# Two hybrid layers: gate rows spread over the q/k chunks, decay products of split rows in one pass, mLSTM heads beside the o chunks and the output projection

## The chip, the cores and the metric

One core of a Trainium2 chip runs the kernel. The metric is the device time of one execution in microseconds (us). The engines are TensorE (PE in the profile; PEld is its weight load), VectorE (DVE), ScalarE (ACT), GpSimd (POOL) and SyncE (SP), which issues the DMAs.

## The reference

The program is two blocks of two layers each, for 256 tokens of width 1024 in float32. The first block (retention, stick-breaking attention, a mixture of experts) is untouched. The change lies in the mixer of both layers of the second block:

```python
def hybrid_mixer(hn, w_in, mlstm_conv_w, mlstm_conv_b, mlstm_gate_b, mlstm_head_g, w_out):
    aq, ak, av, mq, mk, mv, mo, gates = jnp.split(hn @ w_in, split_at, axis=-1)
    ...
    q = apply_rotary(heads(aq, ATTN_HEADS))
    k = apply_rotary(heads(ak, ATTN_HEADS))
    v = heads(av, ATTN_HEADS)
    attn = dilated_attention(q, k, v)
    ...
    qk = jax.nn.silu(depthwise_conv_centred(jnp.concatenate([mq, mk], axis=-1), mlstm_conv_w, mlstm_conv_b))
    ...
    g = (gates + mlstm_gate_b).astype(f32).reshape(b, s, 4, MLSTM_HEADS)
    h_fwd = mlstm_direction(q, k, v, g[0], jax.nn.log_sigmoid(g[1]))
    h_bwd = flip(mlstm_direction(flip(q), flip(k), flip(v), flip(g[2]), flip(jax.nn.log_sigmoid(g[3]))))
    hm = h_fwd + h_bwd
    hm = hm * lax.rsqrt(jnp.mean(hm * hm, axis=-1, keepdims=True) + NORM_EPS)
    ...
    mlstm = (hm * mlstm_head_g.astype(f32) * jax.nn.sigmoid(mo.astype(f32))).astype(hn.dtype)
    return jnp.concatenate([attn, mlstm], axis=-1) @ w_out
```

There are 8 attention heads of 64 and 4 mLSTM heads of 128. Each mLSTM direction needs, per head, a matrix exp(dlog - m): the sum of the log forget gates between key and query, plus the key's input gate, minus a running maximum. Each entry of dlog - m is a key's number plus a query's number, so TensorE makes the matrix as a product of a few rows, added to a mask, and ScalarE takes its exponential.

## The kernel before

The kernel writes the program of each engine by hand, in order; engines meet only at semaphores. Every weight chunk (1 MB, 128 x 2048 numbers) passes four hands: SyncE loads it into a ring of 7 slots, ScalarE rounds it into one of 3 slots of `w_high` (`highs`, L1048), VectorE subtracts to get the low part in `ring_low` (`lows`, L1463), and TensorE multiplies in three products (`mm3`: high by high, low by high, high by low, L510, L568, L569). ScalarE may round chunk i once TensorE has begun chunk i - 2. PSUM's 8 banks are 4 `tiles` (banks 4 to 7) and 4 `sums` (banks 0 to 3), each used in turn; a tile's bank comes free when the count `tile_taken` says so.

A hybrid mixer takes its chunks in this order: q, k, v of the attention (`token_tiles`, 2 chunks each), the mLSTM's q/k in 4 feature chunks (`feature_tile`; between them `at_step` runs the attention heads), 2 chunks of the output gate o, 2 chunks of the mLSTM's v, then 4 chunks of the output projection (`down`, with `o_part` between its row blocks k = 0 to 7). I call these the q, k, v, q/k, o, mLSTM v and projection stretches.

The gates go their own way. TensorE makes 16 gate rows (L844 to L846), VectorE copies them (`gateT`), and after the q tile TensorE picks them into 8 rows (L853). Then VectorE, on 8 partitions, adds the bias (L1785), and ScalarE and VectorE in turn take the log-sigmoid (L1269, L1270, L1792), the running sums (L1796, L1797), and the running maxima (L1799, L1800). Then ScalarE makes one pair of rows for each head (L1276). In VectorE's program this all stands between `rotate(0)`, which takes the q tile out of PSUM, and `rotate(1)`, which takes the k tile out (L1768 to L1772).

For each mLSTM head there are five steps: `ml_decays` (PE: mask and two products for each block of keys, L920, L923, L925), `ml_exp` (ACT, L1311), `ml_scores` (PE, L940), `ml_weigh` (DVE, L1856, L1857), `ml_out` (PE, L953), `ml_norm` (DVE, L1864 to L1872). The operands of L923 and L925 are float32, those of the mask product L920 are rounded (fp32r).

Of the kernel before, what the change touches and what calls it, by code (L numbers as in the profile page):

```python
# [25 lines left out]
P = 128  # L26
D = 1024
S = 256
TB = S // P
KT = D // P  # L30
HALF = 512
# [29 lines left out]
CHUNK = 64  # L61

# [37 lines left out]
LAY_MQK = 6  # L100
LAY_MOV = LAY_MQK + 4
LAY_OUT = LAY_MOV + 4
# [72 lines left out]
def program(nc, a, out):  # L175

    with ExitStack() as ctx:
# [21 lines left out]
        gate_pick = sb("gate_pick", 2, 2, 2 * ML_H)  # L199
        pair_rows = sb("pair_rows", 2 + 2 * ML_H)  # L200
# [10 lines left out]
        acted = sb("acted", 2, HALF)  # L211
# [77 lines left out]
        ml_pair = [piece(15872 + at * S, 2, S) for at in (2, 4)] + [acted[:, i, :].rearrange("p (d t) -> p d t", d=2) for i in range(2)]  # L289
# [5 lines left out]
        ml_lhs = row[:, 0, :, :]  # L295
# [42 lines left out]
        floor_ready = sem("floor_ready")  # L338
        pairs_ready = sem("pairs_ready")
        ml_lhs_ready = sem("ml_lhs_ready")  # L340
# [21 lines left out]
        def _(sp):  # L362
# [72 lines left out]
            for l in range(LAYERS):  # L435
# [5 lines left out]
                for g in (1, 0):  # L441
                    for part in range(2):
                        load(a["w2_mvo"][l, g, part])
# [19 lines left out]
        def _(pool):  # L463
# [15 lines left out]
            pool.dma_start(pair_rows[0:2 * ML_H, :], a["c_pair_rows"]).then_inc(consts_in, 16)  # L479
            pool.dma_start(gate_bias[0:2 * ML_H, :, :].rearrange("p a b -> p (a b)"), a["gate_bias"]).then_inc(consts_in, 16)  # L480
# [13 lines left out]
        def _(pe):  # L494
# [94 lines left out]
            def token_tiles(between=None):  # L589

                pair = open_tiles(TB)
                for part in range(2):
                    if part and between is not None:
                        between()
                    w = slot()
                    for kk in range(4):
                        k = 4 * part + kk
                        for b in range(TB):
# [234 lines left out]
            for l in range(LAYERS):  # L833
# [26 lines left out]
                pe.wait_ge(rot_ready, n["rot"].next())  # L860
                transposes(lambda b, d: rot[:, 1, b, d * P:(d + 1) * P], AT_W // P)
# [35 lines left out]
                heads_turned = n["tile"].value  # L897

# [1163 lines left out]
```

## Time and profile before

| | us |
|---|---|
| median of 3 runs | 2494.33 (2492.78 to 2496.36) |
| profiled execution, its time | 2493.17 |
| profiled execution, its span | 2491.4 |
| TensorE busy | 2306.6 |
| VectorE busy | 1715.9 |
| ScalarE busy | 1341.7 |

The times of the profile are counted from the start of the span. The first hybrid layer's mixer begins near 1689 us, the second's near 2090 us. A row of the order of time gives the start, the length, the engine, the line, and in square brackets how long the engine was idle just before and whom it waited for. In the rows of stretches the parts are the busy time (and number of instructions) of each engine, then TensorE's granted clock as a share of its full speed (1.00 is 2.4 GHz, half of it is the lower level of 1.2 GHz), the busy share of the DMA engines and what they moved. Float32 products have two records each in the profile.

### The profile page before, as it was taken

Reading aid. Unit: us, or ns where it says so; the run is one execution under the profiler, and the core shown is the slowest. Engines: PE = TensorE matmul, PEld = TensorE weight load, DVE = VectorE, ACT = ScalarE, POOL = GpSimd, SP = SyncE. Lnnn points to the kernel's source line nnn. Section 1 sums busy time; section 2 is a strip of 40 time slices with the busy share of each in tenths; the row PEclk is TensorE's granted clock in tenths of the full one; section 3 lists DMA queues with packets and bytes.
Section 4 is the critical chain, followed back from the end, with each engine's and each line's share of the span. In section 5 each row is a group of like instructions: output and inputs, shape, how many; then the busy total and the mean of one; then the engine's idle time right before and its main releaser. Section 6 shows DMA issues by size and latency. Waiting matters only on the chain.

```text
span 2491.4 us, 29751 instructions
## 1 busy us (share of the span) xinstructions
PE 2306.6 (93%) x12286; PEld 1842.0 (74%) x12286; DVE 1715.9 (69%) x1765; ACT 1341.7 (54%) x1308; POOL 19.9 (1%) x40
## 2 busy tenths in 40 slices
PE   8988999888899999999999999976998997897998
PEld 7856998866676767676767666654877986686996
DVE  6455454556688888888888888876656865566773
ACT  3433443333476767676767767653445653444662
POOL 2000000000000000000000000000000000000000
PEclk9989999878899999999999999987998999998999
DMA  8524555421599999999998989873323554322551
GB/s 314 186 85 145 177 186 188 153 82 68 209 338 356 339 357 339 356 338 355 339 367 330 376 318 376 320 272 102 106 86 137 185 188 142 113 85 102 186 183 72
DMA packets 99582, 557.89 MB, mean 224 GB/s; under 512 B 8960, under 2 KB 9136, under 8 KB 54128
## 3 DMA queue, kind: packets, MB, share of 16 engines
q1 hardware_dynamic: 96576, 546.41, 59.7%
q0 software_dynamic: 2864, 9.51, 1.1%
q8 instruction: 99, 1.62, 0.3%
q14 instruction: 43, 0.35, 0.1%
HBM read 554.83 MB, written 1.05 MB: 223 GB/s over the span
## 4 chain that ended last, share of the span: by engine, by line
PE 87%; DVE 8%; ACT 3%; issue 1%; DMA 0%; DVEq 0%; SPq 0%; ACTq 0%
PE bank L510 40%; PE bank L569 18%; PE bank L568 18%; DVE ring_r L1463 2%; PE bank L736 1%; ACT w_high L1048 1%; PE bank L750 1%; PE bank L559 1%; PE bank L764 1%; PE bank L873 1%; PE bank L677 1%; PE bank L893 1%; PE bank L953 1%; DVE arena_r L1470 1%; DVE y_tok L1741 0%
## 5 line engine op out<-in xcount | busy, mean ns | idle before, releaser
L1463 DVE TENSOR_TENSOR ring_r<-ring,w_high 128x2048 fp32r<-128x2048 f32 x519 | 1186.9, 2290 | 480.6 <-ACT w_high L1048 479.5
L1048 ACT ACTIVATE w_high<-ring 128x2048 fp32r<-128x2048 f32 x519 | 992.8, 1916 | 486.2 <-PE bank L510 486.0
L569 PE MATMUL bank<-w_high,arena_r 128*96 128x512 f32 (+1 forms) x2088 | 826.1, 396 | 0.0
L510 PE MATMUL bank<-w_high,arena_r 128*96 128x512 f32 (+1 forms) x1736 | 691.8, 398 | 7.7 <-DVE arena_r L1470 5.0
L568 PE MATMUL bank<-ring_r,arena_r 128*96 128x512 f32 (+1 forms) x1736 | 682.3, 393 | 0.0
L569 PEld LDWEIGHTS bank<-w_high,arena_r 128*96 128x96 f32 (+1 forms) x2088 | 358.3, 172 | 128.6
L510 PE MATMUL bank<-xT_r,w_high 128*128 128x256 f32 x1440 | 412.4, 286 | 15.2 <-DVE arena_r L1752 6.0
L510 PE MATMUL bank<-arena_r,w_high 128*128 128x256 f32 x1440 | 412.3, 286 | 0.0
L510 PE MATMUL bank<-xT_r,ring_r 128*128 128x256 f32 x1440 | 409.6, 284 | 0.0
L510 PEld LDWEIGHTS bank<-w_high,arena_r 128*96 128x96 f32 (+1 forms) x1736 | 290.9, 168 | 123.0 <-issue 9.9
L568 PEld LDWEIGHTS bank<-ring_r,arena_r 128*96 128x96 f32 (+1 forms) x1736 | 291.6, 168 | 109.3 <-issue 1.9
L510 PEld LDWEIGHTS bank<-xT_r,w_high 128*128 128x128 f32 x1440 | 277.5, 193 | 17.7 <-DVE arena_r L1752 6.8
L510 PEld LDWEIGHTS bank<-arena_r,w_high 128*128 128x128 f32 x1440 | 277.6, 193 | 0.0
L510 PEld LDWEIGHTS bank<-xT_r,ring_r 128*128 128x128 f32 x1440 | 276.4, 192 | 0.0
L510 PE MATMUL bank<-w_high,xT_r 128*128 128x512 f32 x352 | 143.0, 406 | 27.2 <-DVE y_tok L1768 26.2
L568 PE MATMUL bank<-ring_r,xT_r 128*128 128x512 f32 x352 | 141.4, 402 | 0.0
L1373 ACT ACTIVATE arena<-bank,par 128x256 f32<-128x256 f32 x88 | 44.9, 560 | 106.3 <-PE bank L510 106.3
L510 PEld LDWEIGHTS bank<-w_high,xT_r 128*128 128x128 f32 x352 | 67.7, 192 | 44.8 <-DVE y_tok L1768 27.7
L568 PEld LDWEIGHTS bank<-ring_r,xT_r 128*128 128x128 f32 x352 | 67.7, 192 | 15.1
L1920 DVE SCALAR_TENSOR_TENSOR arena<-bank,par,arena 128x255 f32<-128x255 f32 x88 | 38.4, 478 | 52.9 <-ACT arena L1373 52.9
L1470 DVE TENSOR_TENSOR arena_r<-bank,arena_r 128x384 fp32r<-128x384 f32 (+1 forms) x90 | 50.5, 574 | 25.8 <-ACT arena_r L1156 16.7
L1028 ACT ACTIVATE arena<-bank 128x512 f32<-128x512 f32 x40 | 23.3, 598 | 66.5 <-PE bank L510 27.8
(273 smaller groups left out, 1457.4 us busy)
## 6 DMA issues: line engine op xcount, KB each, us to landing
ring<-in_moe_up SPq DMA_DIRECT2D x224, 1024.0 KB, 4.8
ring<-in_moe_w_out SPq DMA_DIRECT2D x112, 1024.0 KB, 5.0
ring<-in_w_up SPq DMA_DIRECT2D x44, 1024.0 KB, 4.8
ring<-in_ffn_up SPq DMA_DIRECT2D x22, 1024.0 KB, 4.7
ring<-in_w_down SPq DMA_DIRECT2D x22, 1024.0 KB, 4.9
ring<-in_ret_vg SPq DMA_DIRECT2D x16, 1024.0 KB, 4.8
ring<-in_w_attn SPq DMA_DIRECT2D x12, 1024.0 KB, 4.9
ring<-in_ffn_w_out SPq DMA_DIRECT2D x11, 1024.0 KB, 4.9
```

Source lines behind the costliest of these rows:

```text
L510: ins = nc.tensor.matmul(*args, **kw)
L559: last = nc.tensor.transpose(four[d // 2][:, o:o + P], t[:, b, d * P:(d + 1) * P], ident[:])
L568: nc.tensor.matmul(o, xh, wl, start=False, stop=False)
L569: return nc.tensor.matmul(o, xl, wh, start=False, stop=stop)
L677: nc.tensor.matmul(bank[:, 0:S], k[:, 0:P], q, start=True, stop=False, skip_group_check=True)
L736: last = nc.tensor.matmul(bank[:, q * CAP:(q + 1) * CAP], x_tok[:, b, f * P:(f + 1) * P], choice[:, i, b, :], start=(b == 0), stop=(b == T ...
L750: nc.tensor.matmul(acc[2 * b + h][:], choiceT[0:CAP, i, b, :], rows_e[0:CAP, h * HALF:(h + 1) * HALF], start=True, stop=True).then_inc(flo ...
L1048: nc.scalar.activation(w_high[:, i % HIGHS, :], ring[:, i % SLOTS * SLOT:(i % SLOTS + 1) * SLOT], ACT.Copy)\
L1373: last = nc.scalar.activation(fconv[:, j % 2, i, :], bank[:, i * S:(i + 1) * S], ACT.Identity, bias=parL[:, PAR_FTAP_B + f:PAR_FTAP_B + f ...
L1463: tt(ring_low[:, at], ring[:, at], w_high[:, i % HIGHS, :].bitcast(F32), ALU.subtract)\
L1470: tt(low.rearrange("p k j -> p (k j)"), bank[:, 0:width], high.bitcast(F32).rearrange("p k j -> p (k j)"), ALU.subtract).then_inc(flow.til ...
L1920: last = stt(c[:, i, 1:S], bank[:, i * S:i * S + S - 1], parL[:, w:w + 1], c[:, i, 1:S], ALU.mult, ALU.add)
```

## The change

Four parts, in both hybrid layers.

1. TensorE runs the q, k and v tiles back to back, then the turns of both rotated tiles, then the gate picks. The picks give 16 rows in place of 8.
2. VectorE's and ScalarE's gate steps move behind both rotations and are spread over the q/k stretch: log-sigmoid and sums in its first chunk (`gate_sums`), maxima in the first, the copy of rounded rows in the second (`gate_rows`), the pairs in the third (`gate_pairs`), the floors in the fourth.
3. The decay products take rows that are split into a rounded part and a rest (16 rows in place of 8), with both operands in fp32r.
4. The mLSTM's v chunks now come before the o chunks. `ml_scores` and `ml_decays` of the heads stand inside the o tile (`beside_o`), `ml_out(3)` inside the projection, and the last four blocks of the projection's operand are made in two halves (`ml_scale`, `ml_roots`, one bank each at k = 3 and 5).

```diff
-                token_tiles()
-                pe.wait_ge(flow.tile_taken, n["tile"].value - TB)
+                gate_tile = n["tile"].value
+                for _ in range(3):
+                    token_tiles()
+                for i in range(2):
+                    pe.wait_ge(rot_ready, n["rot"].next())
+                    transposes(lambda b, d: rot[:, i, b, d * P:(d + 1) * P], AT_W // P)
+                heads_turned = n["tile"].value
+                pe.wait_ge(flow.tile_taken, gate_tile)
                 for kind in range(2):
                     bank = open_tile()
                     for d in range(2):
-                        last = nc.tensor.matmul(bank[0:2 * ML_H, d * S:(d + 1) * S], gate_pick[0:16, kind, d, :], gateT[0:16, :],
+                        last = nc.tensor.matmul(bank[0:ROWS, d * S:(d + 1) * S], gate_pick[0:16, kind, d, :], gateT[0:16, :],
                                                 start=True, stop=True)
                     last.then_inc(flow.tile_ready, 1)
-                token_tiles()
-                pe.wait_ge(rot_ready, n["rot"].next())
-                transposes(lambda b, d: rot[:, 0, b, d * P:(d + 1) * P], AT_W // P)
-                token_tiles()
-                pe.wait_ge(rot_ready, n["rot"].next())
-                transposes(lambda b, d: rot[:, 1, b, d * P:(d + 1) * P], AT_W // P)
...
-                        nc.tensor.matmul(bank[:, 0:S], keys[kb], ml_pair[h][0:2 * ML_H, kb, :], start=False, stop=False,
+                        nc.tensor.matmul(bank[:, 0:S], keys[kb], ml_pair[h][0:ROWS, kb, :], start=False, stop=False,
...
+                def beside_o(i):
+                    if i == 1:
+                        ml_scores(0)
+                        ml_decays(1)
+                    if i == 2:
+                        ml_scores(1)
+                        ml_decays(2)
+                    if i == 3:
+                        ml_decays(3)
+                        ml_out(0)
 
                 for j in range(4):
                     feature_tile(lambda: at_step(2 * j))
                     at_step(2 * j + 1)
-                token_tiles(lambda: at_step(AT_H))
+                    if j == 2:
+                        ml_floors()
+                token_tiles(lambda i: at_step(AT_H) if i == 2 else None)
+                v_tiles = n["tile"].value
                 at_step(AT_H + 1)
-                token_tiles(lambda: ml_decays(0))
-                ml_scores(0)
...
+                ml_decays(0)
+                token_tiles(beside_o)
                 ml_scores(2)
+                ml_scores(3)
                 ml_out(1)
-                ml_decays(3)
-                ml_scores(3)
+                ml_out(2)
+                pe.wait_ge(ml_o_taken, 2 * (ml0 + 2))
                 transposes(lambda b, d: o_tok[:, b, d * P:(d + 1) * P], KT // 2)
                 at_turned = n["tile"].value
-                ml_out(2)
-                ml_out(3)
...
-                    if k == KT // 2:
+                    if k == 2:
+                        ml_out(3)
+                    if k in (3, 5):
+                        if k == 3:
+                            pe.wait_ge(ml_o_taken, 2 * (ml0 + ML_H))
                         pe.wait_ge(mixed_ready, n["mixed"].next())
-                        transposes(lambda b, d: o_tok[:, b, AT_W + d * P:AT_W + (d + 1) * P], KT // 2)
+                        transposes(lambda b, d: o_tok[:, b, AT_W + (k - 3 + d) * P:AT_W + (k - 2 + d) * P], 2)
+                    if k in (4, 6):
                         all_taken()
```

The pairs after the change, made first by VectorE (its `gate_pairs`, with the low parts of the split rows added) and then by ScalarE (the second `gate_pairs`, one copy for each head):

```python
                def gate_pairs():
                    ...
                    step(ts(li, high[:, 0, :, :], of(0), of(1), ALU.mult, ALU.add))
                    stt(ml_lhs[0:ROWS], lw, of(2), li, ALU.mult, ALU.add).then_inc(ml_lhs_ready, 1)
                    vec.wait_ge(ml_lhs_ready, l + 1)
                    step(ts(li, high[:, 1, :, :], of(3), of(4), ALU.mult, ALU.add))
                    stt(lw, mx, of(5), li, ALU.mult, ALU.add).then_inc(pair_base_ready, 1)
...
                def gate_pairs():
                    act.wait_ge(pair_base_ready, l + 1)
                    for h in range(ML_H):
                        nc.scalar.activation(ml_pair[h][0:ROWS, :, :].rearrange("p d t -> p (d t)"),
                                             row[0:ROWS, 2, :, :].rearrange("p d t -> p (d t)"), ACT.Copy,
                                             scale=pair_rows[0:ROWS, 6 + h:7 + h]).then_inc(pairs_ready, 1)
```

VectorE's program of a hybrid layer, where the k tile (`rotate(1)`) is taken out, before the change (scans are printed as SCALAR_TENSOR_TENSOR with `ones_row` or on 8x256):

```order
L1789 SCALAR_TENSOR_TENSOR arena<-arena 8x512
L1463 TENSOR_TENSOR ring_r<-ring,w_high 128x2048
L1792 SCALAR_TENSOR_TENSOR arena<-arena 8x512
L1796 SCALAR_TENSOR_TENSOR arena<-ones_row,arena 8x256
L1797 SCALAR_TENSOR_TENSOR arena<-ones_row,arena 8x256
L1798 TENSOR_TENSOR arena<-arena 8x512
L1799 SCALAR_TENSOR_TENSOR arena<-arena 8x256
L1800 SCALAR_TENSOR_TENSOR arena<-arena 8x256
L1801 TENSOR_SCALAR arena<-arena,pair_rows 8x512
L1802 SCALAR_TENSOR_TENSOR arena<-arena 8x512
L1463 TENSOR_TENSOR ring_r<-ring,w_high 128x2048
L1768 TENSOR_TENSOR y_tok<-bank,rope 128x8x32 x4
```

All of it stands ahead of the last row, the rotation of the k tile.

After the change, from the lows that follow `rotate(0)` on:

```order
L1506 TENSOR_TENSOR ring_r<-ring,w_high 128x2048 x2
L1811 TENSOR_TENSOR y_tok<-bank,rope 128x8x32 x4
L1814 TENSOR_TENSOR arena<-y_tok 128x8x32
L1815 TENSOR_TENSOR arena<-y_tok 128x8x32
L1811 TENSOR_TENSOR y_tok<-bank,rope 128x8x32 x4
L1814 TENSOR_TENSOR arena<-y_tok 128x8x32
L1815 TENSOR_TENSOR arena<-y_tok 128x8x32
L1506 TENSOR_TENSOR ring_r<-ring,w_high 128x2048 x2
L1833 TENSOR_SCALAR arena<-bank,gate_bias 16x256 x4
L1837 SCALAR_TENSOR_TENSOR arena<-arena 16x512
L1506 TENSOR_TENSOR ring_r<-ring,w_high 128x2048
L1870 TENSOR_REDUCE neg_max<-bank 128x2
```

Both rotations are now done, and two more lows, before the first gate step (L1833).

And the eight rows that follow on VectorE:

```order
L1841 SCALAR_TENSOR_TENSOR arena<-arena 16x512
L1843 SCALAR_TENSOR_TENSOR arena<-ones_row,arena 16x256
L1844 SCALAR_TENSOR_TENSOR arena<-ones_row,arena 16x256
L1845 TENSOR_TENSOR arena<-arena 16x512
L1870 TENSOR_REDUCE neg_max<-bank 128x2
L1848 SCALAR_TENSOR_TENSOR arena<-arena 16x256
L1849 SCALAR_TENSOR_TENSOR arena<-arena 16x256
L1850 SCALAR_TENSOR_TENSOR arena<-arena 16x512
```

The twelve gate steps that stood ahead of the k tile's rotation (L1768) now stand behind it, and behind them come the row maxima of the attention scores (L1870), between which the sums and the running maxima are set.

TensorE's program at the first heads of the mLSTM, before the change (L940 is `ml_scores`, L969 the floors, L953 `ml_out`):

```order
L940 MATMUL bank<-arena 128x256 x2
L969 MATMUL bank<-ident,arena 128x4 x4
L920 MATMUL bank<-ml_mask_r,ident_r 128x384
L923 MATMUL bank<-arena 128x256
L925 MATMUL bank<-arena 128x128
L920 MATMUL bank<-ml_mask_r,ident_r 128x384
L923 MATMUL bank<-arena 128x256
L925 MATMUL bank<-arena 128x128
L940 MATMUL bank<-arena 128x256 x2
L953 MATMUL bank<-arena,y_tok 128x129 x6
L920 MATMUL bank<-ml_mask_r,ident_r 128x384
```

Each head's decays stand next to another head's scores and outputs, with no product of a weight chunk between.

After it, inside the o tile (L519, L577, L578 are the three products of a weight chunk, L956 is `ml_scores`, L927 the mask):

```order
L577 MATMUL bank<-ring_r,xT_r 128x512
L578 MATMUL bank<-w_high,arena_r 128x512
L956 MATMUL bank<-arena 128x256 x2
L927 MATMUL bank<-ml_mask_r,ident_r 128x384
L930 MATMUL bank<-arena_r 128x256
L932 MATMUL bank<-arena_r 128x128
L927 MATMUL bank<-ml_mask_r,ident_r 128x384
L930 MATMUL bank<-arena_r 128x256
L932 MATMUL bank<-arena_r 128x128
L519 MATMUL bank<-w_high,xT_r 128x512
L577 MATMUL bank<-ring_r,xT_r 128x512
```

The same products stood behind both tiles in a row; now each head's stands between products of weight chunks, with 12 or more of them before the next head.

## Rows read from the trace of the kernel before

**Rows 1.** The page of the profile: span, busy engines, shares of the ending chain.
```profile
span 2491.4 us, 29751 instructions
...
PE 2306.6 (93%) x12286; PEld 1842.0 (74%) x12286; DVE 1715.9 (69%) x1765; ACT 1341.7 (54%) x1308; POOL 19.9 (1%) x40
...
PE 87%; DVE 8%; ACT 3%; issue 1%; DMA 0%; DVEq 0%; SPq 0%; ACTq 0%
```

**Rows 2.** Busy time by stretch, first hybrid mixer; then clock, DMA share, GB/s.
```profile
1714.73:1725.93 11.20, 11.20 (x48) 9.08 (x49) 7.88 (x12) 3.07 (x3) 0.00 (x0) 1.00 0.55 189
1725.93:1739.61 13.68, 1.04 (x9) 0.79 (x7) 8.21 (x16) 5.26 (x7) 0.00 (x0) 0.67 0.00 0
1739.61:1753.20 13.59, 13.59 (x50) 10.88 (x51) 5.33 (x4) 5.38 (x5) 0.00 (x0) 0.83 0.44 154
1753.20:1754.07 0.87, 0.87 (x10) 0.87 (x9) 0.00 (x0) 0.84 (x2) 0.00 (x0) 1.00 0.00 0
1754.07:1798.62 44.55, 44.55 (x317) 38.56 (x317) 28.30 (x52) 19.80 (x32) 0.00 (x0) 1.00 0.28 96
1812.01:1852.13 40.12, 35.59 (x165) 28.78 (x165) 20.37 (x49) 15.51 (x26) 0.00 (x0) 0.89 0.14 53
1852.13:1877.60 25.47, 23.83 (x105) 19.11 (x103) 15.37 (x28) 11.79 (x20) 0.00 (x0) 0.97 0.45 165
```

**Rows 3.** TensorE's waits, 1683 to 1900 us: total, times, longest.
```profile
PE bank L510 <- DVE y_tok L1768: 13.9, 2, 12.6
```

**Rows 4.** TensorE's waits, 2090 to 2310 us, the second hybrid mixer.
```profile
PE bank L510 <- DVE y_tok L1768: 12.3, 2, 11.1
```

**Rows 5.** VectorE in order of time, 1715 to 1746 us.
```profile
1723.23 0.67 DVE L1792 SCALAR_TENSOR_TENSOR arena<-arena 8x512 f32<-8x512 f32 x1
...
1727.71 0.67 DVE L1802 SCALAR_TENSOR_TENSOR arena<-arena 8x512 f32<-8x512 f32 x1
1733.69 2.29 DVE L1463 TENSOR_TENSOR ring_r<-ring,w_high 128x2048 fp32r<-128x2048 f32 x1 [5.31 <-ACT w_high L1048]
```

**Rows 6.** ScalarE in order of time, 1678 to 1735 us.
```profile
1728.95 1.50 ACT L1276 ACTIVATE arena<-arena,pair_rows 8x512 f32<-8x512 f32 x2
```

**Rows 7.** TensorE in order of time, 1695 to 1702 us.
```profile
1700.06 0.28 PE L845 MATMUL bank<-arena_r,g_high 128*16 128x256 f32 x1
1700.18 0.28 PE L846 MATMUL bank<-xT_r,g_low 128*16 128x256 f32 x1
```

**Rows 8.** TensorE in order of time, 1796 to 1856 us.
```profile
1817.45 0.34 PE L920 MATMUL bank<-ml_mask_r,ident_r 128*128 128x384 f32 x1
1817.72 0.69 PE L923 MATMUL bank<-arena 8*128 8x256 f32 x2
1818.26 0.38 PE L925 MATMUL bank<-arena 8*128 8x128 f32 x2
1818.57 0.45 PE L920 MATMUL bank<-ml_mask_r,ident_r 128*128 128x384 f32 x1
...
1849.62 2.51 PE L953 MATMUL bank<-arena 128*128 128x129 f32 x12 [3.60 <-DVE arena_r L1470]
```

**Rows 9.** TensorE in order of time, 1783 to 1797 us.
```profile
1791.29 0.66 PE L883 MATMUL bank<-ident,arena 128*128 128x128 f32 x4
```

**Rows 10.** ScalarE in order of time, 1734 to 1880 us.
```profile
1787.00 0.60 ACT L1306 ACTIVATE arena<-bank 128x512 f32<-128x512 f32 x1
...
1812.40 1.28 ACT L1341 ACT_TABLE_LOAD   x1
1813.70 1.92 ACT L1048 ACTIVATE w_high<-ring 128x2048 fp32r<-128x2048 f32 x1
...
1846.77 0.31 ACT L1320 ACTIVATE junk<-arena 128x128 f32<-128x128 f32 x1
...
1848.08 1.08 ACT L1056 ACTIVATE arena_r<-bank 128x512 fp32r<-128x512 f32 x2
```

**Rows 11.** VectorE in order of time, 1844 to 1852 us.
```profile
1848.78 1.29 DVE L1470 TENSOR_TENSOR arena_r<-bank,arena_r 128x512 fp32r<-128x512 f32 x2 [1.00 <-ACT arena_r L1056]
```

More of the change, by code:

```diff
@@ L440, in _ @@
                     load(a["w2_mqk"][l, j])
-                for g in (1, 0):
+                for g in range(2):
                     for part in range(2):
@@ L592, in token_tiles @@
                 for part in range(2):
-                    if part and between is not None:
-                        between()
                     w = slot()
@@ L597, in token_tiles @@
                         k = 4 * part + kk
+                        if between is not None and k and kk % 2 == 0:
+                            between(k // 2)
                         for b in range(TB):
@@ L1312, in ml_exp, with gate_exps, gate_rows @@
                     last.then_inc(d_exp, 1)
+                def gate_exps():
+                    act.wait_ge(forget_in, n["forget"].next())
+                    r = row[0:ROWS, 4, :, :].rearrange("p d t -> p (d t)")
+                    step(nc.scalar.activation(r, r, ACT.Exp))
+                    nc.scalar.activation(r, r, ACT.Ln, bias=1.0).then_inc(forget_log, 1)
+                def gate_rows():
+                    act.wait_ge(rows_ready, n["rows"].next())
+                    nc.scalar.activation(row_high[0:ROWS].rearrange("p i d t -> p (i d t)"),
+                                         row[0:ROWS, 2:4, :, :].rearrange("p i d t -> p (i d t)"), ACT.Copy).then_inc(row_high_ready, 1)
+                    r = row[0:ROWS, 4, :, :].rearrange("p d t -> p (d t)")
+                    nc.scalar.activation(r, r, ACT.Exp).then_inc(floor_ready, 1)
+                def gate_pairs():
+                    act.wait_ge(pair_base_ready, l + 1)
+                    for h in range(ML_H):
+                        nc.scalar.activation(ml_pair[h][0:ROWS, :, :].rearrange("p d t -> p (d t)"),
+                                             row[0:ROWS, 2, :, :].rearrange("p d t -> p (d t)"), ACT.Copy,
+                                             scale=pair_rows[0:ROWS, 6 + h:7 + h]).then_inc(pairs_ready, 1)
                 def ml_squares(h0, h1):
-                    act.wait_ge(flow.tile_taken, n["tile"].value)
+                    act.wait_ge(ml_o_taken, 2 * (ml0 + h1))
                     for h in range(h0, h1):
@@ L1332, in _ @@
                     at_exp(2 * j + 1)
+                    if j == 1:
+                        gate_rows()
+                    if j == 2:
+                        gate_pairs()
+                        n["tile"].next()
                     at_take(2 * j)
-                highs(base + LAY_MOV + 3)
+                highs(base + LAY_MVO + 3)
                 at_take(AT_H - 1)
@@ L1779, in _ @@
                 rotate(0)
-                li, lf, lw, mx, tmp = [row[0:2 * ML_H, i, :, :] for i in range(5)]
+                lows(base + LAY_MQK)
+                rotate(1)
+                lows(base + LAY_MQK + 2)
+                skip(TB + 4)
+                hand_over()
+                li, lf, lw, mx, tmp = [row[0:ROWS, i, :, :] for i in range(5)]
                 for kind, dst in ((0, li), (1, lf)):
@@ L1806, in _, with gate_sums @@
-                lows(base + LAY_MQK + 2)
-                skip(2 + TB + 2)
+                def gate_sums():
+                    vec.wait_ge(forget_log, n["flog"].next())
+                    step(stt(lf, lf, 0.0, tmp, ALU.min, ALU.subtract))
+                    one = ones_row[0:ROWS, :]
+                    scan(tmp[:, 0, :], one, lf[:, 0, :], 0.0, ALU.mult, ALU.add)
+                    step(scan(tmp[:, 1, ::-1], one, lf[:, 1, ::-1], 0.0, ALU.mult, ALU.add))
+                    step(tt(lw, li, tmp, ALU.subtract))
```

223 lines of the change are left out of this document (114 added, 109 removed).

## The prediction

> **What bounds the kernel now.** I read the page first: TensorE is busy 93% of the span, and the chain that ended last is 87% TensorE, 8% VectorE, 3% ScalarE, 0% DMA [rows 1]. So a change pays where it shortens TensorE's program or fills TensorE's idle time. Then I read the table of stretches of the first hybrid mixer, and TensorE's waits beside it [rows 2 to 4].
>
> The k tile is what an undisturbed token tile costs: 11.20 us, all of it busy, at clock 1.00. Right behind it TensorE does 1.04 us of work in 13.68 us. The v tile that follows takes 13.59 us at clock 0.83, so it pays 13.59 - 11.20 = 2.4 us for the lower level of the clock after the idle time [rows 2]. The waits name what was late: VectorE's rotation, L1768, in two waits of 13.9 us together, of which one is 12.6 us [rows 3]; in the second layer 12.3 us [rows 4]. The order of time on VectorE tells why. The gate steps L1792 to L1802 run from 1723.23 to 1728.38, then VectorE waits 5.31 us for ScalarE's rounded chunk, which stands behind ScalarE's own gate work (two pair copies 1.50 us), and only at 1735.98 (1733.69 + 2.29) can the k tile be rotated [rows 5, 6]. That is a detour over small rows on 8 partitions, and TensorE waits at its end.
>
> The second loss is at the mixer's end. From 1812.01 to 1852.13 TensorE is busy 35.59 of 40.12 us, so 4.5 us are idle, and the clock is 0.89; in the projection behind it 0.97 [rows 2]. The largest wait is 3.60 us, before L953, for the low part of the projection's operand [rows 8].
>
> **Part 1, gates behind the rotations.** The wait for L1768 is for banks. After the change VectorE takes the q tile while TensorE computes k (11.2 us against 3.6 us from a rotation's start to both banks free, 1735.98 to the v tile's start at 1739.61 [rows 2, 5]), and the k tile while TensorE computes v. Chunks keep pace: one takes TensorE 11.20/2 = 5.6 us, ScalarE 1.92 and VectorE 2.29 us [rows 2, 5, 10]. The picks cost the same as before, since the columns streamed stay 256. So both waits go: 13.9 us, and 2.4 us of slow clock with them. What is late next: the turn of the k tile needs the v tile's banks, which ScalarE copies in 1.2 us while TensorE turns q (0.87 us [rows 2]); I leave 0.3 us of wait inside the rounding.
>
> What it costs in the q/k stretch: TensorE is busy all 44.55 us there, VectorE 28.30, ScalarE 19.80 [rows 2], so 16 us of VectorE and 25 of ScalarE are free. The gate steps fill 5.2 us of VectorE [rows 5], plus two more steps of 0.67 for the split. They fit in sum, but engines work in order. Sums and maxima (first chunk) delay the next score maximum by about 1.1 us, and TensorE uses its exponential over 2 us after it is made, so nothing shows. The tight place is the third chunk. VectorE makes the pair rows (4 x 0.67 = 2.7 us) after a score maximum that ended one exponential ahead of 1787.00, near 1786.25 by estimate, ScalarE then four pair copies (2 x 1.50, less overlap, 2.9 us), and only then the copy L1306 (0.60 us), which before ran at 1787.00 [rows 5, 6, 10]. That gives 1786.25 + 2.7 + 2.9 + 0.6 = 1792.5. TensorE wants it for the turn L883 at 1791.29 [rows 9], or 1791.7 as the floors now stand ahead. So TensorE waits 0.8 to 1.1 us there, and about 0.4 us one step later, since VectorE is then 2 us late for the next maximum. I take 1.5 us.
>
> **Part 2, decay products in one pass.** Per block of keys there is now 0.27 (mask), 0.54 (256 columns, two records) and 0.31 us (128 columns): 1.12 us from mask to mask [rows 8]. For rounded operands the nearest row is the gate product, 256 columns at 0.12 us from start to start [rows 7]. So the 256-column product falls from 0.54 to 0.12. No row has a rounded product of 128 columns: below it is half of 0.12, 0.06; above it stays at 0.31. I take 0.15, nearer to the former, as it has the same kind of operands. That saves 0.42 + 0.16 = 0.58 us, 8 times a layer: 4.6 us (3.4 to 5.4). The contraction over 16 rows instead of 8 costs nothing that a row shows: over 128 rows 256 columns cost the same 0.12.
>
> **Part 3, heads beside the o tile and the projection.** This removes the 4.5 us idle. The time at the lower clock level in 1812 to 1852 is 2 x 0.11 x 40.12 = 8.8 us, worth at most 4.4 us of work, and in the projection 2 x 0.03 x 25.47 = 1.5, worth 0.8: together 5.2 us [rows 2]. It brings two waits back. First, the turns of the attention's half stand behind the normalisation of head 1, which needs `ml_out(1)` and lasts about 2.5 us on VectorE, of which `ml_out(2)` covers most: 0.6 us. Second, ahead of the projection come, behind that normalisation, ScalarE's squares (1846.77 to 1848.08, 1.3 us), a root (under 0.31, the row of one square), the first rounding and the low parts of two banks (0.6 + 0.65 + 0.65): 3.5 us, of which the turns cover 0.87 [rows 2, 10, 11]. So TensorE waits 2.7 us. In the present kernel 3.60 us of wait is there, and after it TensorE's first products are slow, so I expect a stretch at the lower clock again, worth 1.8 us (0 to 2.4, the v tile's price). Within the projection the normalisation of head 3 ends just as block k = 2 does; 0.1 us.
>
> The Trainium skill ("ScalarE: Activation LUTs", section "What ACT_TABLE_LOAD costs") says that a switch of table set costs about 1.28 us of load and some 1.38 us of drain beside it. Here a load of 1.28 us starts at 1812.40 and the next activation at 1813.70 [rows 10], so no drain shows. By the page the exponentials of head 0, behind the exponential's table load, would come 1.4 us later, and as they have only 0.5 us in hand in my schedule, TensorE would wait 0.9 us a layer; the sum would be 1.8 us longer.
>
> **Sum, first layer.** Removed: 13.9 + 2.4 + 4.6 + 4.5 + 5.2 = 30.6 us. Added: 1.5 + 0.6 + 2.7 + 1.8 = 6.6 us. Net 24.0 us. The second layer's waits are 13.9 - 12.3 = 1.6 us smaller: 22.4 us. Together 46.4 us. The profiled execution took 2493.17 us, so 2446.8; it lay 1.2 us below the median of the runs (2494.33), within their scatter. I say 2447.
>
> **Rivals.** (a) The gate work does not fit: the 7.9 us (5.2 + 2.7) on VectorE and the 5.8 us (two exponential steps of 0.6, the row copy, floors, pairs) on ScalarE reach TensorE up to half. For it: VectorE's free 16 us lie in pieces between its waits for TensorE. Against it: the attention's steps use a result one chunk half after it is made. Price: 6.9 - 1.5 = 5.4 us a layer, 2458. (b) Rounded narrow products are no faster, because the mask's and weights' loads bound them: 9.2 us come back, 2456. (c) The stall moves to the v tile, if the chunk's rounding or the banks are late there: half of the 16.3 us a layer stays, 2463 to 2465. Against it: 5.6 us a chunk against 4.2 us for both roundings, and VectorE has 11 us for the k rotation (3.6 us and a last write) with 2 x 2.29. (d) Slower than before: the heads beside the o tile form one chain, decays, exponential, the next decays, and a chunk's two roundings (1.92 + 2.29 = 4.2 us) stand between them on ScalarE and VectorE. If each of the eight places where a head now stands between weight products waits for such a pair, 8 x 4.2 = 34 us a layer are added, more than the 24 gained; it decides from the sixth place on. Then 2513. Against it: each place has 5.6 us of weight products behind it, and my schedule has each exponential ready. (e) The skill's table drain: 2449, beside the forecast.
>
> **How the numbers follow.** Forecast 0.60, own range 2438 to 2454: low, no slow clock behind the wait (-3.6), no wait in the third chunk (-3), the narrow product at its lower bound (-1.6); high, that product unchanged (+2.5), full v-tile price (+1.2) and two more waits of 1 us a layer. (a) 0.15, (b) 0.06, (c) 0.07, (d) 0.05, (e) 0.05; 0.02 for no effect at all. The range that leaves out (d), the last 0.02 and most of (c) is 2438 to 2462. A measurement of this kernel tells 0.2%, 5 us, from no change. Faster 0.92, same 0.02, slower 0.06.
>
> **What would show it.** In the new profile: no wait of TensorE over 1 us between the q tile and the first q/k chunk, and the three tiles at clock 1.00 in some 34 us; the q/k stretch at 45 to 47 us, with a wait of about 1 us before a turn in its fourth chunk; decays of 0.5 to 0.6 us from mask to mask; the o tile without idle time; one wait of 2 to 3 us before the projection and a clock under 1.00 behind it. Wrong would be the forecast if ScalarE's rounding shows as what ends TensorE's waits in the o tile, or if the q/k stretch grows by over 4 us.

## The result, and the profile after

The changed kernel takes 2435.1 us, median of 4 runs (2433.22 to 2439.37), beside 2493.56 us for the kernel before, median of 4 (2492.11 to 2496.36). The ratio is 0.9767, with a 95% interval of 0.975 to 0.9784: faster, by some 58 us where 47 were forecast. The time lies just below the range's low end of 2438. The profiled execution took 2434.72 us; its span is 58.5 us shorter than that of before.

The page of the changed kernel, which answers to [rows 1]:

```profile
span 2432.9 us, 29703 instructions
...
PE 2279.9 (94%) x12254; PEld 1826.0 (75%) x12254; DVE 1720.2 (71%) x1773; ACT 1342.3 (55%) x1312; POOL 19.9 (1%) x40
...
PE 88%; DVE 7%; ACT 3%; issue 2%; DMA 0%; DVEq 0%; SPq 0%; ACTq 0%
```

TensorE's busy time fell by 26.7 us, so less than half of the gain is busy time that became shorter (cheaper decay products, a higher clock, and the tensors' places, below); the rest, 31.8 us, is idle time that went. The busy time of VectorE grew by only 4.3 us (it has eight more instructions, and the gate steps run over 16 partitions).

The stretches of the first hybrid mixer, which answer to [rows 2]: the q, k and v tiles, turns and picks, the four q/k chunks, the mLSTM's v tile with the last attention heads, the o tile with the mLSTM heads, the attention half's turn with the wait behind it, the projection.

```profile
1697.33:1708.50 11.17, 11.17 (x50) 9.00 (x49) 5.47 (x5) 3.83 (x2) 0.00 (x0) 1.00 0.54 188
1708.50:1719.70 11.20, 11.20 (x49) 9.00 (x48) 8.94 (x15) 3.84 (x2) 0.00 (x0) 1.00 0.55 189
1719.70:1730.92 11.22, 11.22 (x49) 8.95 (x48) 8.47 (x13) 4.25 (x3) 0.00 (x0) 1.00 0.51 187
1730.92:1734.59 3.67, 3.67 (x26) 2.33 (x24) 0.69 (x2) 2.75 (x6) 0.00 (x0) 1.00 0.00 0
1734.59:1779.23 44.64, 44.29 (x312) 38.10 (x312) 35.10 (x64) 23.51 (x36) 0.00 (x0) 1.00 0.27 95
1779.23:1793.55 14.32, 14.32 (x79) 12.14 (x78) 11.71 (x27) 9.65 (x16) 0.00 (x0) 1.00 0.44 146
1793.55:1818.86 25.31, 24.80 (x126) 19.71 (x125) 14.88 (x33) 13.72 (x19) 0.00 (x0) 1.00 0.22 84
1818.86:1822.57 3.71, 1.10 (x9) 0.89 (x9) 2.50 (x5) 2.53 (x11) 0.00 (x0) 1.00 0.00 0
1822.57:1848.36 25.79, 25.79 (x116) 21.18 (x116) 18.43 (x39) 11.64 (x20) 0.00 (x0) 0.93 0.47 163
```

From the q tile to the first q/k chunk TensorE now has no idle time, and every stretch up to the projection stands at clock 1.00. Only the projection is below it.

TensorE's waits from 1683 to 1860 us in the changed kernel (us in total, times, longest), beside [rows 3]. The two waits of L568 are for the normalised tokens at the mixer's two ends, and the one of L853 stands ahead of the gate products, as 3.35 us of it did before the change:

```profile
PE bank L568 <- DVE y_tok L1771: 29.0, 2, 21.8
PE bank L853 <- DVE arena_r L1795: 3.3, 1, 3.3
PE bank L519 <- issue: 2.6, 1, 2.6
PE bank L557 <- DVE arena L1941: 0.5, 1, 0.5
PE bank L892 <- ACT arena L1316: 0.4, 2, 0.2
```

The 13.9 us are gone. The other three are those that the prediction named, in their places: the turn in the third chunk (L892), the turn behind a head's normalisation (L557), and the start of the projection (L519).

To account for all of the 58.5 us I cut both traces at the first turn of each mixer and each feed-forward part (the start of L559 before, L568 after). The lengths in us:

| | up to mixer 1 | mixer 1 | FFN 1 | mixer 2 | FFN 2 and end |
|---|---|---|---|---|---|
| before | 1688.94 | 196.08 | 204.58 | 195.18 | 206.62 |
| after | 1685.98 | 169.70 | 203.11 | 169.36 | 204.80 |
| difference | -2.96 | -26.38 | -1.47 | -25.82 | -1.82 |

The mixers give 52.2 us. The other 6.3 us come from parts in which the change touches no instruction. That is what the prediction did not have at all.

### The profile page after: what moved, and what is told of

Its sections match the earlier page's. It is cut to its first block, busy times and chain, and to the rows that moved or that the text cites. A ratio compares the mean times of both kernels' runs of the same rounds, so it can differ in the third digit from the quotient of the medians.

```text
span 2432.9 us, 29703 instructions
## 1 busy us (share of the span) xinstructions
PE 2279.9 (94%) x12254; PEld 1826.0 (75%) x12254; DVE 1720.2 (71%) x1773; ACT 1342.3 (55%) x1312; POOL 19.9 (1%) x40
## 4 chain that ended last, share of the span: by engine, by line
PE 88%; DVE 7%; ACT 3%; issue 2%; DMA 0%; DVEq 0%; SPq 0%; ACTq 0%
PE bank L519 40%; PE bank L578 19%; PE bank L577 19%; PE bank L745 1%; DVE ring_r L1506 1%; PE bank L759 1%; ACT w_high L1073 1%; PE bank L568 1%; PE bank L773 1%; PE bank L557 1%; PE bank L686 1%; PE bank L882 1%; DVE y_tok L1784 0%; DVE stats L1483 0%; DVE arena_r L1795 0%
## 5 line engine op out<-in xcount | busy, mean ns | idle before, releaser
L578 PE MATMUL bank<-w_high,arena_r 128*96 128x512 f32 (+1 forms) x2088 | 823.0, 394 | 0.0
L519 PE MATMUL bank<-w_high,arena_r 128*96 128x512 f32 (+1 forms) x1736 | 690.2, 398 | 9.6 <-issue 5.2
L577 PE MATMUL bank<-ring_r,arena_r 128*96 128x512 f32 (+1 forms) x1736 | 680.9, 392 | 0.0
L578 PEld LDWEIGHTS bank<-w_high,arena_r 128*96 128x96 f32 (+1 forms) x2088 | 357.0, 171 | 126.2
L519 PE MATMUL bank<-xT_r,w_high 128*128 128x256 f32 x1440 | 408.1, 283 | 15.6 <-DVE arena_r L1795 6.1
L519 PE MATMUL bank<-arena_r,w_high 128*128 128x256 f32 x1440 | 414.8, 288 | 0.0
L519 PE MATMUL bank<-xT_r,ring_r 128*128 128x256 f32 x1440 | 407.1, 283 | 0.0
L519 PEld LDWEIGHTS bank<-w_high,arena_r 128*96 128x96 f32 (+1 forms) x1736 | 291.2, 168 | 122.6 <-issue 15.6
L577 PEld LDWEIGHTS bank<-ring_r,arena_r 128*96 128x96 f32 (+1 forms) x1736 | 291.7, 168 | 107.0 <-issue 1.9
L519 PEld LDWEIGHTS bank<-xT_r,w_high 128*128 128x128 f32 x1440 | 275.9, 192 | 18.9 <-issue 7.0
L519 PEld LDWEIGHTS bank<-arena_r,w_high 128*128 128x128 f32 x1440 | 275.8, 192 | 0.0
L519 PEld LDWEIGHTS bank<-xT_r,ring_r 128*128 128x128 f32 x1440 | 275.2, 191 | 0.0
L519 PE MATMUL bank<-w_high,xT_r 128*128 128x512 f32 x352 | 140.0, 398 | 1.0 <-DVE arena_r L1619 1.0
L577 PE MATMUL bank<-ring_r,xT_r 128*128 128x512 f32 x352 | 138.6, 394 | 0.0
L519 PEld LDWEIGHTS bank<-w_high,xT_r 128*128 128x128 f32 x352 | 66.0, 188 | 16.7 <-DVE arena_r L1619 1.2
L577 PEld LDWEIGHTS bank<-ring_r,xT_r 128*128 128x128 f32 x352 | 66.1, 188 | 15.5
L568 PE MATMUL bank<-ident,y_tok 128*128 128x128 f32 x64 | 14.6, 423 | 44.4 <-DVE y_tok L1771 44.4
```

The lines of the kernel that those rows point to most:

```text
L519: ins = nc.tensor.matmul(*args, **kw)
L568: last = nc.tensor.transpose(four[d // 2][:, o:o + P], t[:, b, d * P:(d + 1) * P], ident[:])
L577: nc.tensor.matmul(o, xh, wl, start=False, stop=False)
L578: return nc.tensor.matmul(o, xl, wh, start=False, stop=stop)
```

## What took time from the untouched parts: the place of the tensors

The diff also changes one tensor's size: `gate_pick` holds 2 x 2 x 16 numbers in place of 2 x 2 x 8, 128 bytes more in each partition. Every tensor declared behind it, `arena` and `arena_r` among them, moves by 128 bytes. The theory: TensorE's products depend on where their operand lies, and it is this that shortens the untouched parts. The rival: the extra 6 us are scatter of the upstream parts between executions, or DMAs that fall otherwise. Two kernels tell them apart, the old program with the new places and the new program with the old places.

```diff
 # pad128: the kernel before
+        sb("pad", 32)
```

> The kernel before, with an unused tensor of 32 numbers (128 bytes a partition) behind gate_pick, so that every later tensor lies where it lies in the changed kernel. No instruction changes. Theory L (layout): the start to start time of the products in down (weights from arena_r) falls from 0.232 to 0.227 us, and with some 1270 such products the time falls by about 7 us, to 2486 to 2488. Rival T (timing): the 6.3 us that the changed kernel gained outside the two mixers come from another phase of the clock level or from chance, then the time stays at 2493.6 within 2 and the spacing at 0.232.

Measured: 2485.17 us (2483.93 to 2486.65, 5 runs), ratio 0.9958, interval 0.9945 to 0.9972. An unused tensor makes the kernel before 0.4% faster.

```diff
 # after_old_layout: the changed kernel
-        gate_pick = sb("gate_pick", 2, 2, ROWS)
+        sb("hole", 32)
...
+        gate_pick = sb("gate_pick", 2, 2, ROWS)
```

> The changed kernel, with gate_pick moved behind all other tensors and a hole of its old size left in its place, so that the other tensors lie as before. Theory L: down's products start every 0.232 us again and the time is 2441 to 2443. Rival T: 2435 within 2, spacing 0.227.

Measured: 2441.78 us (2439.11 to 2444.13, 5 runs), ratio 0.9785, interval 0.9772 to 0.9798. The span is 2440.0 us, 7.1 us over that of the changed kernel, and 5.2 of these lie outside the mixers: its parts are 1688.86, 170.17, 203.71, 170.74 and 206.49 us. So the effect shows from both sides, and some 7 us of the changed kernel's gain by spans, 6.7 by medians, are put down to the places and not to the schedule. The size is less sure than the effect: by the ratios (0.9785 against 0.9767) it is 4.5 us, and these two intervals overlap, while the padded kernel's excludes 1. Nor does the first part tell much in a single trace: with the same places as the changed kernel's 1685.98 us it took 1684.23 us in one version below (`high_first`) and 1690.05 us in another (`heads_after_o`).

The rows say where it acts. Products of the first feed-forward part (1895 to 2085 us) in the kernel before, by form: busy time, mean ns of one.

```profile
L568 PE MATMUL bank<-ring_r,arena_r 128*128 128x512 f32 x88 | 34.7, 395 | 0.0
L569 PE MATMUL bank<-w_high,arena_r 128*128 128x512 f32 x88 | 34.7, 395 | 0.0
L510 PE MATMUL bank<-w_high,arena_r 128*128 128x512 f32 x88 | 34.7, 394 | 0.0
```

The same lines with the pad of 128 bytes (the line numbers are one higher):

```profile
L511 PE MATMUL bank<-w_high,arena_r 128*128 128x512 f32 x88 | 34.2, 389 | 0.0
L570 PE MATMUL bank<-w_high,arena_r 128*128 128x512 f32 x88 | 34.2, 389 | 0.0
L569 PE MATMUL bank<-ring_r,arena_r 128*128 128x512 f32 x88 | 34.2, 389 | 0.0
```

On average these 264 products are 5 to 6 ns shorter. In the changed kernel with the old places they are as long as before:

```profile
L578 PE MATMUL bank<-ring_r,arena_r 128*128 128x512 f32 x88 | 34.7, 395 | 0.0
```

In the changed kernel itself this line (there L577) has 389 ns. A product's length in the trace overlaps the next one; their distance is read from two starts, in the last feed-forward part of the kernel before:

```profile
2439.75 0.39 PE L510 MATMUL bank<-w_high,arena_r 128*128 128x512 f32 x1
...
2442.78 0.40 PE L568 MATMUL bank<-ring_r,arena_r 128*128 128x512 f32 x1
```

and in the padded one:

```profile
2439.78 0.39 PE L569 MATMUL bank<-ring_r,arena_r 128*128 128x512 f32 x1
...
2442.73 0.39 PE L570 MATMUL bank<-w_high,arena_r 128*128 128x512 f32 x1
```

Thirteen products apart in both: 3.03/13 = 0.233 us against 2.95/13 = 0.227 us, at the same clock of 1.00. The Trainium skill ("TensorE: Matmul & The Clock Gate", section "Step-by-step: what each phase is for") has a matmul take as many cycles as columns are streamed; by it I estimate 512/2.4 GHz = 0.213 us. The trace lies above that in both layouts, and by a different amount in each.

Is it a matter of the 128 bytes, or of any other place? Two more pads of the kernel before, `sb("pad", 16)` and `sb("pad", 64)`, 64 and 256 bytes.

> The kernel before with an unused tensor of 64 bytes a partition behind gate_pick: the arena begins at byte 152896 of a partition (64 above a multiple of 256), where the kernel before has 152832 (a multiple of 256) and pad128 152960 (128 above). If any other place helps, 2485 to 2488 and 0.227 us from product to product in down; if only the distance of 128 helps, 2493 to 2495 and 0.232.

> The same with 256 bytes: the arena begins at 153088, a multiple of 256 again. If the place within 256 bytes counts, as before: 2493 to 2495 and 0.232 us. If pad128 was faster because some tensor simply lies further back, 2485 to 2488 and 0.227.

Measured: 64 bytes give 2480.36 us (2475.62 to 2480.8, 4 runs), ratio 0.9945 (0.993 to 0.996). 256 bytes give 2493.35 us (2491.54 to 2497.23, 10 runs), ratio 1.0002 (0.9992 to 1.0011). So a shift by itself does nothing, and of the four places tried the two that lie a multiple of 256 bytes apart give the same time. With 64 bytes the three lines are not alike:

```profile
L511 PE MATMUL bank<-w_high,arena_r 128*128 128x512 f32 x88 | 34.7, 394 | 0.0
L570 PE MATMUL bank<-w_high,arena_r 128*128 128x512 f32 x88 | 34.5, 392 | 0.0
L569 PE MATMUL bank<-ring_r,arena_r 128*128 128x512 f32 x88 | 34.1, 388 | 0.0
```

Here only one of the three gained all of the 6 ns, and yet the kernel as a whole gains at least as much as with 128 bytes (the two intervals overlap). The other kinds of product explain that. I averaged the distance from start to start for each kind over each trace, slow ones left out, and multiplied the difference by their number. TensorE's products come out 7.4 us shorter with 128 bytes, 11.1 us with 64 and 0.2 us with 256; in the changed kernel they are 6.9 us shorter, and with the old places 0.4 us longer. Each padded kernel's gain by this sum lies within its measured interval, and the 7.2 us between the changed kernel's two layouts meet the 7.1 us of their spans, so the rate of the products is enough to explain the effect. Not every kind gains: the 256-column products that stream `arena_r` go from 0.120 to 0.122 us with 128 bytes.

In the three lines above, `w_high` and `ring_r` are streamed (512 columns), and both are declared ahead of `gate_pick`, so they do not move. Only the 128 x 128 operand from `arena_r`, which is loaded ahead of each product, moves. There it is the place of the loaded operand that counts. By what mechanism stays open.

## Taking the schedule apart

**The gate work in one block.** The prediction's rival (a) was that the gate work does not fit beside the q/k chunks. Here all gate steps stand behind the picks, none between the chunks; the rotations stay ahead of them.

```diff
 # gates_together: VectorE's program (ScalarE's likewise)
+                gate_sums()
+                gate_maxima()
+                gate_pairs()
...
-                    if j == 0:
-                        gate_sums()
...
-                    if j == 0:
-                        gate_maxima()
-                    if j == 2:
-                        gate_pairs()
```

> The changed kernel with the gate steps of VectorE and ScalarE not spread: all of them stand in one block behind the picks, ahead of the first q/k chunk. Theory S: the spreading matters, as the block takes 5.2 + 2.7 us of VectorE and about 5.5 us of ScalarE in turn, some 13 us, of which the first half of a q/k chunk and its scores cover 4.4; TensorE waits 6 to 9 us at the first turns of the attention, 2449 to 2455. Rival R: only the rotations had to come first, and the attention's steps have enough in hand: 2435 to 2438.

Measured: 2460.1 us (2458.84 to 2461.92, 4 runs), ratio 0.9858 (0.9843 to 0.9873), 25.0 us over the changed kernel. TensorE's waits, from 1683 to 1870 us, have one line that is new:

```profile
PE bank L892 <- ACT arena L1308: 10.5, 1, 10.5
```

VectorE in order of time in this kernel, between 1733 and 1757 us, shows the path to it:

```profile
1733.90 1.66 DVE L1831 TENSOR_SCALAR arena<-bank,gate_bias 16x256 f32<-16x256 f32 x4 [3.85 <-PE bank L868]
...
1745.37 0.74 DVE L1861 SCALAR_TENSOR_TENSOR arena<-arena,pair_rows 16x512 f32<-16x512 f32 x1
1750.53 2.29 DVE L1504 TENSOR_TENSOR ring_r<-ring,w_high 128x2048 fp32r<-128x2048 f32 x1 [4.42 <-ACT w_high L1073]
1752.73 1.28 DVE L1871 TENSOR_REDUCE neg_max<-bank 128x2 f32<-128x512 f32 x2
```

Gates from 1733.90 to 1746.11, then ScalarE's four pair copies, its rounding of a chunk, the low part, and only then the first score maxima and the exponential, for which TensorE's turn at 1754.35 waits. That is 20.4 us in a row from 1733.90, and TensorE had 9.2 us of work for them (1734.6 to 1743.8). This is the detour of [rows 5, 6] in another place. The mixers last 182.75 and 182.50 us, 13.1 us over the changed kernel each: 10.5 us of wait and 2.6 us that I put down to the clock, which is 0.91 from 1734.60 to 1790.00. So of the 16.5 us that the changed kernel gains between the q tile and q/k, the move behind the rotations alone would keep 3.4 by these figures, and the spreading keeps the rest.

**The heads behind the o tile.** The steps of `beside_o` all run behind the whole o tile; the rest of part 3 stays.

```diff
 # heads_after_o: TensorE's program
-                token_tiles(beside_o)
+                token_tiles()
+                for i in range(1, 4):
+                    beside_o(i)
```

> The changed kernel with the o tile whole, and scores, decays and ml_out(0), which stood inside it, right behind it. The work is the same. Theory H: the placing inside the tile hides the exponentials between the decays and keeps the clock up; now waits of 2 to 3 us a layer and a lower clock over the small products cost 4 to 6 us a layer, 2443 to 2447. Rival W: only the order of v ahead of o counts, the exponentials are hidden by scores anyway: 2435 to 2438.

Measured: 2442.84 us (2438.45 to 2447.64, 4 runs), ratio 0.9784 (0.9769 to 0.9799). That interval overlaps the changed kernel's, so the time alone does not tell them apart; by the two traces the mixers are 174.75 and 173.69 us, 5.0 and 4.3 longer. (This trace is of the slowest of the four executions, and 4.1 us of its surplus lie ahead of the first mixer, which this change does not touch.) Little of it is wait. TensorE in order of time in this kernel:

```profile
1813.84 0.44 PE L927 MATMUL bank<-ml_mask_r,ident_r 128*128 128x384 f32 x1
...
1815.61 0.45 PE L927 MATMUL bank<-ml_mask_r,ident_r 128*128 128x384 f32 x1 [0.96 <-ACT arena L1323]
1815.98 0.58 PE L930 MATMUL bank<-acted_r,arena_r 16*128 16x256 f32 x1
...
1816.60 0.69 PE L927 MATMUL bank<-ml_mask_r,ident_r 128*128 128x384 f32 x1
```

One wait of 0.96 us for a head's exponential, and behind it the mask product lasts 0.69 us where it lasted 0.44: the lower clock. The stretch from 1797.50 to 1823.00 is at clock 0.87, where the changed kernel's (1793.55 to 1818.86) is at 1.00. Over the first mixer the records of the clock have 24.6 us at the lower level against 16.1, and 8.5 us more at half the rate cost up to 4.2 us. So I read the gain of the o chunks as cover for short waits, and through it the clock.

**Float32 rows for the decays.** Part 2 undone: the 16 split rows stay, but they are kept as float32.

```diff
 # f32_decays: the changed kernel
-        row_r = piece(15872, 5, 2, S, of=arena_r)
+        row_r = piece(15872, 5, 2, S)
...
-        ml_pair += [acted_r[:, i * HALF:(i + 1) * HALF].rearrange("p (d t) -> p d t", d=2) for i in range(2)]
+        ml_pair += [acted[:, i, :].rearrange("p (d t) -> p d t", d=2) for i in range(2)]
```

> The changed kernel with the operands of the decay products (16 rows, split as before) in float32 instead of fp32r. Everything else stands as it is. Theory P: all of these products lie on TensorE's path, mask to mask goes from 0.72 to about 1.12 us, 8 times a layer, so 6.4 us more in both layers, 2441 to 2442.5. Rival N: the products of a head lie where TensorE would wait for an exponential anyway: 2435 to 2437.

Measured: 2446.34 us (2444.76 to 2447.87, 4 runs), ratio 0.9806 (0.9791 to 0.9821), 5.6 us a layer over the changed kernel, more than any theory here had. TensorE in order of time in the changed kernel, one block of keys:

```profile
1793.55 0.42 PE L927 MATMUL bank<-ml_mask_r,ident_r 128*128 128x384 f32 x1
1793.90 0.38 PE L930 MATMUL bank<-arena_r 16*128 16x256 f32 x1
1794.12 0.22 PE L932 MATMUL bank<-arena_r 16*128 16x128 f32 x1
1794.27 0.44 PE L927 MATMUL bank<-ml_mask_r,ident_r 128*128 128x384 f32 x1
```

and with float32 rows:

```profile
1793.63 0.42 PE L927 MATMUL bank<-ml_mask_r,ident_r 128*128 128x384 f32 x1
1793.98 0.69 PE L930 MATMUL bank<-arena 16*128 16x256 f32 x2
1794.52 0.38 PE L932 MATMUL bank<-arena 16*128 16x128 f32 x2
1794.83 0.45 PE L927 MATMUL bank<-ml_mask_r,ident_r 128*128 128x384 f32 x1
```

From mask to mask 0.72 against 1.20 us, 0.48 us in 8 blocks: 3.8 us a layer. By the traces the mixers are 6.4 and 6.2 us longer, and the records of the clock have 22.5 us at the lower level in the first mixer where the changed kernel has 16.1; 6.4 us more at half the rate cost up to 3.2 us. The products and the clock together, up to 7.0 us, are enough for the difference.

**The projection's first operand earlier.** What is left before the projection is 2.6 us. In the changed kernel ScalarE makes the mLSTM half's squares and root (1818.84 to 1820.45) while the turned attention half waits for its rounding, which starts at 1820.36. This version takes the rounding first.

```diff
 # high_first: ScalarE's program
+                high_tiles(o_high[:, 0:KT // 2, :], 2)
...
-                high_tiles(o_high[:, 0:KT // 2, :], 2)
```

> The changed kernel with ScalarE's two roundings of the attention half ahead of the squares and the root of mLSTM heads 0 and 1. Theory C (chain): the 2.6 us that TensorE waits ahead of the projection are ScalarE's chain behind head 1's normalisation; the wait falls to about 1.3 us, and if the clock then stays at its upper level the time falls by 1.5 to 3 us a layer, 2429 to 2432.5. Rival B (bank): what counts is VectorE's low parts behind its ml_weigh(3), or the later std of heads 0 and 1 holds up block 3 of the projection: 2435 within 1.5.

Measured: 2430.26 us (2429.22 to 2432.74, 5 runs), ratio 0.9746 (0.9732 to 0.9759). TensorE in order of time in this kernel, and ScalarE:

```profile
1820.03 0.47 PE L519 MATMUL bank<-w_high,arena_r 128*128 128x512 f32 x1 [1.83 <-issue]
```

```profile
1817.80 1.08 ACT L1081 ACTIVATE arena_r<-bank 128x512 fp32r<-128x512 f32 x2 [3.68 <-PE bank L557]
```

The wait falls from 2.61 to 1.83 us, 0.8 us a layer; the slow products behind it stay. The medians differ by 4.8 us, which is more than the traces of the mixers show (0.8 and 2.4 us), and the intervals just overlap. That the wait fell is shown. How much of the 4.8 us it is worth is not.

**Both kinds of gain together.** The last version has the rounding first and, behind `gate_pick`, a pad of 48 numbers (192 bytes), which puts them, within 256 bytes, where the pad of 64 bytes had put them in the kernel before.

```diff
 # high_first_192: high_first
+        sb("pad", 48)
```

> The changed kernel with the high parts ahead of the squares (2430.3 us before), and an unused tensor of 48 numbers behind gate_pick: arena and every tensor behind it move by 192 bytes, from byte 152960 to 153152, which lies 64 bytes behind a multiple of 256, as arena lay in the kernel before with 64 bytes added. If the place within 256 bytes sets the product's time and that of 64 is the best: the kernel before gained 4.8 us from 128 to 64 (2485.2 to 2480.4), so 2425 to 2427. If only being off a multiple of 256 counts: 2430, within 2. If the gain of 64 bytes was scatter of that run, or depends on another tensor's place: 2430 or above.

Measured: 2428.17 us (2422.62 to 2428.76, 5 runs), ratio 0.9736 (0.972 to 0.9752). It is the lowest of all, by 2.1 us, but its interval overlaps that of the version without the pad, so the time does not show that 64 is better than 128 bytes for this program.

## Why the prediction was partly wrong

**What held.** The wait for the k tile's rotation went and nothing took its place: from the q tile to the first q/k chunk 53.77 us became 37.26, so -16.5 where -16.3 stood in the sum. The k and v tiles run at clock 1.00, in 11.20 and 11.22 us. In the stretch from the end of q/k to the projection 53.51 us became 43.34, -10.2, where the prediction's terms give the same (4.6 + 4.5 + 4.4 removed, 0.6 + 2.7 added). That they meet so closely is in part luck: the decays gave less than their part of it (below), and before the change the projection's first product started at 1851.78, 0.35 us ahead of the bound in [rows 2], so from first product to first product it is 9.8 us. The two waits that were to come came as forecast: 0.5 us for 0.6 at the turn, 2.6 us for 2.7 ahead of the projection, with slow products behind:

```profile
1822.57 0.47 PE L519 MATMUL bank<-w_high,arena_r 128*128 128x512 f32 x1 [2.61 <-issue]
...
1823.63 0.63 PE L577 MATMUL bank<-ring_r,arena_r 128*128 128x512 f32 x1
1824.06 0.63 PE L578 MATMUL bank<-w_high,arena_r 128*128 128x512 f32 x1
```

Seven of them stand 0.43 us apart, which costs 1.4 us of the 1.8 taken for the clock. The table drain of rival (e) doesn't show. ScalarE in order of time in the changed kernel:

```profile
1792.34 1.28 ACT L1381 ACT_TABLE_LOAD   x1
1793.64 1.91 ACT L1073 ACTIVATE w_high<-ring 128x2048 fp32r<-128x2048 f32 x1
```

The next activation starts 1.30 us after the load, as before the change, and TensorE's only wait for a head's work in the o tile and behind it is the 0.5 us. With the 1.38 us of drain that the Trainium skill ("ScalarE: Activation LUTs", section "What ACT_TABLE_LOAD costs") adds to the load it would have started at 1795.0, by my estimate (1792.34 + 1.28 + 1.38); the trace does not agree.

**What failed: a cost of nothing outside the mixers.** The sum was made over the two mixers alone, and so held the rest of the program, 2100 us, to be unchanged. It is 6.3 us shorter by the traces, and the two versions with exchanged places put this down to `gate_pick`, which moved the tensors. The diff showed the resized tensor; I counted the columns that it streams and not where it pushes what is declared behind it. With the old places the kernel takes 2441.8 us, within the prediction's range.

**What failed: the second layer's discount.** I took 1.6 us off because TensorE's wait is that much shorter there [rows 3, 4]. But there the k tile itself ran slower in the kernel before:

```profile
2114.80:2127.60 12.80, 12.78 (x48) 10.22 (x49) 9.43 (x15) 3.06 (x3) 0.00 (x0) 0.87 0.47 164
```

It lasts 12.80 us against 11.20 in the first layer [rows 2]. VectorE's detour begins with the q tile's end and does not look at the k tile, so a slower k tile only takes time from the wait: from the q tile's end to the first product of the v tile it is 28.02 us in both layers (1711.59 to 1739.61, 2111.69 to 2139.71). The change gives both back: the second mixer gained 25.8 us, not 22.4.

**What was mis-sized.** The third chunk: 1.5 us of wait was taken, 0.4 is there, and the q/k stretch took 44.64 us against 44.55. VectorE's four steps took 2.65 us for 2.7 and ScalarE's copies 2.47 for 2.9, and the copy L1316 0.57 for 0.6. From the start of the pair rows (1766.95) to the copy's end (1772.67) that is 5.72 us, where the terms add up to 6.2, and TensorE came to its turn at the same 1772.67, where the prediction had it 5.45 us behind the start. So it waited 0.15 us there, and 0.20 us one step later. The decay products: I gave the 256-column product 0.12 us, and it takes 0.22 from start to start. The mask ahead of it takes 0.35 in place of 0.27, but it did so before the change too, in the blocks other than the one that I had read. Behind the mask at 1818.57 [rows 8] comes

```profile
1818.94 0.69 PE L923 MATMUL bank<-arena 8*128 8x256 f32 x2
```

That is 0.37 us from mask to product, and a block of 1.20 to 1.22 us at the upper clock, not 1.12. The block now is 0.72 us where I had 0.54, so some 3.8 us are saved a layer and not 4.6, as the version with float32 rows has it too. Undoing that part costs more, 5.6 us, and more time at the lower clock came with it. The projection with what follows it: from its first product on it became 0.1 us shorter (33.24 to 33.11), where the sum had 1.0 more.

**The books.** By spans 58.5 us were gained and 46.4 forecast, 12.1 apart: 6.3 outside the mixers; 2.4 in the first mixer (1.4 for the third chunk, 1.1 for the projection, 0.2 for the tiles, less 0.4 between q/k and the projection); 3.4 in the second, 1.6 of them the discount. Inside the mixers the version with the old places has 340.9 us for both and the changed kernel 339.1. Some of these 1.9 us may be the places again, but the time at the lower clock differs too (33.8 against 28.4 us), so that share is not shown.

## What to carry to other kernels

Look in a diff not only for instructions that move but for tensors that change their size: a shift of 128 bytes behind one of them was worth 0.2 to 0.4% of a kernel that TensorE bounds, on lines that nobody touched. Compare two versions only with the places held the same, by a pad, before a small difference is put down to the schedule. And a wait that is shorter because the engine came later is no smaller loss: measure from the work that both layers have in common, not from the length of the wait.

## What was not expected of the hardware

The rate of TensorE's products changes with the place of an SBUF operand, in the lines shown that of the loaded one: 0.233 us from start to start for 512 columns with `arena` at one place, 0.227 us 128 bytes further, and 0.232 us with the tensors 256 bytes further than in the kernel before:

```profile
2439.81 0.40 PE L570 MATMUL bank<-w_high,arena_r 128*128 128x512 f32 x1
...
2442.83 0.39 PE L511 MATMUL bank<-w_high,arena_r 128*128 128x512 f32 x1
```

The other is how much clock goes with little idle time. Behind the o tile (the heads in a row) TensorE did 4.8 us of the heads' products and waited 0.96 us, and from then on its products are slow. In the changed kernel, with the o chunks between the heads, the same products and a wait of 0.5 us leave the clock at 1.00 up to the projection.
